# Attention output by channel with values stationary in 64 columns, two heads beside each other, in a three-layer mixer network

## The chip, the cores and the metric

One Trainium2 chip, one of its cores. The metric is the device time of one execution in microseconds (us); 3267.2 us is the median of three runs before the change (3267.18 to 3267.66).

## The reference

`x` is 256 tokens by 2048 channels. Two layers of a first kind are followed by one of a second kind. The change touches the first kind alone:

```
h = rmsnorm(x, g_pre_mix); proj = h @ w_in
y_a = conformer_conv(proj[..., :1024])       # 512 channels: 31 taps, layer norm, silu
y_b = dilated_attention(proj[..., 1024:4096]) # 16 heads of 64 channels
y_c = pool_mixer(proj[..., 4096:])           # 512 channels
y = concat(rms_normalize(y_a), rms_normalize(y_b), rms_normalize(y_c)) * g_mix
x = x + rmsnorm(y @ w_out, g_post_mix)       # then the gated FFN
```

Each attention pattern gives a maximum, a sum and an output; together they are one softmax with a bias of log(count), so a head is `exp(s - max) @ v / sum`, and `y_b` is normed over its 1024 channels.

## The kernel before

**Weights.** They are streamed through a ring of four units of 128x1024 (`WS`, by DMA). ScalarE (ACT) rounds a unit to `WH` (line 855), VectorE (DVE) makes the rest `WL` (line 1473), and TensorE (PE) makes three products per tile (line 2053, the helper `mm`). A unit may be split once TensorE is done with the unit four before it. Twelve products of 512 columns, or 24 of 256, make one unit.

**Units of a layer.** 72 units of the input product (nine chunks of eight, `U_IN1`), then 32 of the output product, then the FFN. Units 0 to 15 and 64 to 71 have channels on the partitions, the others tokens. After a unit's products `mixers_pe(pe, mm, l, u)` (lines 1757 to 1848) puts in the mixers' small products of that unit; `mixers_act` (line 490) and `mixers_dve` (line 1055) do the same in ACT's and DVE's lists. Which step stands at which unit is written out by hand in the tables of lines 100 to 110. Engines work through their lists in order and meet by semaphores. In ACT's list the split of unit u + 4 stands ahead of the mixers of u; in DVE's behind them, except at the last unit of a chunk, where it is ahead, and the evacuation of chunk 8 (line 1483) is also ahead of the mixers of 71.

**Attention.** Heads 0 to 7 run under units 38 to 55, 8 to 15 under 62 to 71. For a pair TensorE makes scores (64 rows each, two heads beside each other); DVE negates with bias (line 1087) and takes the minimum (line 1090); ACT takes exponentials and their sums (line 513); TensorE turns the result by four transposes (line 1835), ACT copies it to `probT` (line 506). The output has `probT` stationary (128x128) and 64 columns of `v_nat` moving: tokens on the partitions, four products a head. After every fourth head DVE divides by the sums (lines 1097, 1102), ACT takes squares with their sums over the free axis (line 528). At unit 72 DVE adds them, ACT takes the root (line 532), DVE norms `y_b` (line 1131), and at 74 TensorE turns it by sixteen transposes (line 1846); ACT and DVE make its high and low halves in `XT` (lines 500, 1067). Unit 72 + kt of the output product needs `XT`'s tile kt; tiles 4 to 11 are the attention's.

**Conv branch.** 31 taps on four tiles by DVE (line 1589), from unit 16; sums over the channels by TensorE with a matrix of ones (`column_sums`, in bank 3, which the scores of odd heads also use): mean at 55, variance at 57, then on ACT root, SiLU table and SiLU (lines 494, 553), square (line 557), then the sums for its norm at 61, whose root is `conv_root_act`. Before SiLU DVE takes the reciprocal of the root (line 1060) and multiplies (line 1062).

**Pool branch.** Four windows on DVE (lines 1624 to 1629), the first ahead of unit 72, the others at 72, 75 and 76; its products at unit 78.

Of the kernel before, what the change touches and what calls it, by code (L numbers as in the profile page):

```python
# [14 lines left out]
P = 128  # L15
# [90 lines left out]
conv_until = lambda u: 0 if u < CONV_FROM else min(11 * (u - CONV_FROM + 1) // 4 if u < 38 else 60 + 4 * (u - 37), 4 * TAPS)  # L106
YB_TURN_AT = YB_LOW_AT = 74
WINDOWS_AT = (71, 72, 75, 76)
POOL_AT, POOL_RMS_AT, POOL_SPLIT_AT = 78, 80, 82
heads_at = lambda table, u: [h for h in range(HEADS) if table[h] == u]  # L110

# [21 lines left out]
def build(nc, a, out, stop=None):  # L133
    with ExitStack() as ctx:  # L134
# [49 lines left out]
        q_nat, k_nat, v_nat = scr(9528, NT, 1024), scr(11576, NT, 1024), scr(13624, NT, 1024)  # L184
# [8 lines left out]
        y_b = q_nat  # L193
        yb_n = k_nat
# [80 lines left out]
        ssb, rmsb, rinvb = SM[:, 84:86], SM[:, 86:88], SM[:, 88:90]  # L275
        ssb4 = SM[:, 140:148].rearrange("p (t g) -> p t g", t=NT)
# [35 lines left out]
        s_S, s_sb, s_nm, s_p, s_ptr, s_pt, s_o, s_rd, s_yb = (sem("s_" + n) for n in "S sb nm p ptr pt o rd yb".split())  # L312
        s_sqr, s_col, s_std, s_rstd, s_ya, s_ycn, s_lna = (sem("s_" + n) for n in "sqr col std rstd ya ycn lna".split())
        s_ssb, s_sbs, s_rb, s_rbi, s_ybn, s_ybt, s_yh, s_yt = (sem("s_" + n) for n in "ssb sbs rb rbi ybn ybt yh yt".split())
# [169 lines left out]
        def conv_root_act(act, l):  # L484

            act.wait_ge(s_rstd, 3 * l + 1)
            act.wait_ge(s_col, 4 * l + 3)
            act.activation(XL[:, 0, :], PS[:, SUM_BANK, 0:S], ACT.Sqrt, scale=1.0 / 512, bias=epsc).then_inc(s_std, 1)

        def mixers_act(act, l, u):  # L490
# [10 lines left out]

            for h in heads_at(TURN_AT, u):
                act.wait_ge(s_ptr, 16 * l + h + 1)
                if h >= 2:
                    act.wait_ge(s_o, 16 * l + h - 1)
                act.activation(probT[:, h % 2, :], PS[:, 6, :], ACT.Copy).then_inc(s_pt, 1)
            for h in heads_at(SCORES_AT, u):
# [11 lines left out]
            for g in [g for g in range(4) if SQUARES_AT[g] == u]:  # L519

                act.wait_ge(s_yb, 4 * l + g + 1)
                if g == 1:
                    act.wait_ge(s_sqr, 9 * l + 6)
                if g >= 2:
                    act.wait_ge(s_ssb, 8 * l + 2 * g - 2)
                for t in range(NT):
                    at = (2 * (g % 2) + t) * 256
                    act.activation(T3[:, at:at + 256], y_b[:, t, 256 * g:256 * g + 256], ACT.Square,
                                   accum_out=ssb4[:, t, g:g + 1]).then_inc(s_ssb, 1)
                if g == 3:  # L530
                    act.wait_ge(s_sbs, l + 1)
                    act.activation(rmsb, ssb, ACT.Sqrt, scale=1.0 / 1024, bias=epsc).then_inc(s_rb, 1)
            if u == MEAN_AT + 1:

                act.wait_ge(s_lna, 3 * l + 1)
                act.wait_ge(s_ssb, 8 * l + 2)
                act.activation(sq, acc, ACT.Square).then_inc(s_sqr, 1)
# [26 lines left out]
            if u == YB_TURN_AT:  # L564
                for i in range(8):
                    if i % 2 == 0:
                        act.wait_ge(s_ybt, 4 * l + i // 2 + 1)
                    y_high(4 + i, PS[:, 4 + i // 2, (i % 2) * S:(i % 2 + 1) * S])
            if u == POOL_AT:
# [6 lines left out]
                act.wait_ge(s_ssb, 8 * l + 8)  # L576
# [273 lines left out]
        def _(act):  # L850
# [108 lines left out]
            for l in range(DEPTH):  # L959
# [6 lines left out]
                for c in range(9):  # L966
# [12 lines left out]
                    if 2 <= c < 8:  # L979
                        n = c - 2  # L980
                        base = IN_BASE[c]
                        dst = (q_nat, k_nat, v_nat)[n % 3]
                        half = n // 3
                        product_done(q, 8 * c + 7)
                        for t in range(NT):
                            ins = act.activation(dst[:, t, half * 512:(half + 1) * 512], PS[:, base + t, :], ACT.Copy,
# [68 lines left out]
        def mixers_dve(dve, l, u):  # L1055
# [36 lines left out]
            for h in heads_at(OUTPUT_AT, u):  # L1092
                if h % 4 == 3:

                    g = h // 4
                    dve.wait_ge(s_o, 16 * l + h + 1)
                    dve.reciprocal(rden[:, 8 * g:8 * g + 8], den[:, 8 * g:8 * g + 8]).then_inc(s_rd, 1)
                    dve.wait_ge(s_rd, 4 * l + g + 1)
                    o = PS[:, 7, :].rearrange("p (h t e) -> p h t e", h=4, t=NT)
                    r = rden[:, 8 * g:8 * g + 8].rearrange("p (h t) -> p h t", t=NT)  # L1100
                    dst = y_b[:, :, 256 * g:256 * g + 256].rearrange("p t (h e) -> p h t e", e=64)
                    dve.tensor_tensor(dst, o, r[:, :, :, None].to_broadcast((P, 4, NT, 64)), ALU.mult).then_inc(s_yb, 1)
# [21 lines left out]
            if u == SQUARES_AT[3]:  # L1124
                dve.wait_ge(s_ssb, 8 * l + 8)
                dve.tensor_reduce(ssb, ssb4, AX, ALU.add).then_inc(s_sbs, 1)
                dve.wait_ge(s_rb, l + 1)
                dve.reciprocal(rinvb, rmsb).then_inc(s_rbi, 1)
                dve.wait_ge(s_rbi, l + 1)
                for t in range(NT):  # L1130
                    dve.tensor_scalar(yb_n[:, t, :], y_b[:, t, :], rinvb[:, t:t + 1], None, ALU.mult).then_inc(s_ybn, 1)
            if u == YB_LOW_AT:
                for i in range(8):
                    y_low(4 + i, 4 + 2 * (i // 2) + 1, PS[:, 4 + i // 2, (i % 2) * S:(i % 2 + 1) * S])
# [334 lines left out]
        def _(dve):  # L1469
# [122 lines left out]
            def rope_half(l, w, half, i):  # L1592
# [3 lines left out]
                v = (q_nat, k_nat)[w][:, :, half * 512:(half + 1) * 512].rearrange("p t (h e) -> p t h e", e=64)  # L1596
# [39 lines left out]
            for l in range(DEPTH):  # L1636
# [30 lines left out]
                pool_window(l, 0)  # L1667
# [89 lines left out]
        def mixers_pe(pe, mm, l, u):  # L1757
# [23 lines left out]
            if u == RMS_AT:  # L1781
                pe.wait_ge(s_std, 3 * l + 1)
                pe.wait_ge(s_sqr, 9 * l + 6)
                column_sums()
            if u in TURN_QK_AT:
                i = TURN_QK_AT.index(u)
                half, src = i // 2, (q_nat, k_nat)[i % 2]
                pe.wait_ge(s_roped, 8 * l + 2 * i + 2)

                if i == 2:  # L1790
                    pe.wait_ge(s_pt, 16 * l + 8)
                    pe.wait_ge(s_yb, 4 * l + 2)
                if i == 3:
                    pe.wait_ge(s_qk, 4 * l + 3)
                for j in range(4):
                    for t in range(NT):
                        b = TURN_QK_BANK[i] + j // 2
                        last = pe.transpose(PS[:, b, (j % 2) * S + t * P:(j % 2) * S + (t + 1) * P],
                                            src[:, t, (4 * half + j) * P:(4 * half + j + 1) * P], ident)
                last.then_inc(s_qkt, 1)  # L1800
            for h in heads_at(OUTPUT_AT, u):
                pe.wait_ge(s_pt, 16 * l + h + 1)
                if h % 8 == 0:

                    pe.wait_ge(s_freeN, N_IN1 * l + 3 * (h // 8) + 3)
                if h % 4 == 0 and h:
                    pe.wait_ge(s_yb, 4 * l + h // 4)
                for t in range(NT):
                    o = PS[:, 7, (h % 4) * 128 + t * 64:(h % 4) * 128 + (t + 1) * 64]
                    for k in range(2):  # L1810
                        last = mm(o, probT[:, h % 2, k * S + t * P:k * S + (t + 1) * P], v_nat[:, k, h * 64:(h + 1) * 64], k == 0, k == 1)
                last.then_inc(s_o, 1)
            for h in heads_at(SCORES_AT, u):
# [4 lines left out]
                if h == 8:  # L1818
                    pe.wait_ge(s_std, 3 * l + 2)
# [18 lines left out]
            if u == YB_TURN_AT:  # L1838

                pe.wait_ge(s_freeT, T_LAYER * (l + 1))  # L1840
# [456 lines left out]
```

## Time and profile before

| | |
|---|---|
| median of three runs | 3267.2 us |
| the profiled execution | 3268.17 us, span 3266.4 us |
| TensorE products | 3243.0 us busy (99%), x16149 |
| VectorE, ScalarE, GpSimd | 62%, 50%, 8% |
| granted TensorE clock, mean | 0.999 |
| HBM | 184 GB/s over the span |

Durations of products are modelled to their end and overlap; the distance between starts is what a product costs. A product of plain f32 shows as two records.

### The profile page before, as it was taken

What the parts mean: (1) busy time and instruction counts of PE and PEld (TensorE: products, weight loads), DVE (VectorE), ACT (ScalarE), POOL (GpSimd) and SP (SyncE); (2) the same over time, 40 slices, a digit from 0 to 9 for tenths busy, and PEclk for the clock granted to TensorE, in tenths of its full rate; (3) what the DMA queues carried; (4) which work ended last, traced back from release to release, by engine and by line L of the source; (5) the groups of instructions that cost most, each with busy time, mean ns of one, the idle gap of its engine ahead of it and who ended that gap; (6) DMA issues with size and microseconds to landing.
All of it is one profiled execution on the core that took longest, in us unless ns stands there. A gap on an engine that the chain in (4) does not pass through costs nothing. (4 is left out here: it accounts for less than half of the span.)

```text
span 3266.4 us, 43477 instructions
## 1 busy us (share of the span) xinstructions
PE 3243.0 (99%) x16149; PEld 2743.3 (84%) x16149; DVE 2030.9 (62%) x2439; ACT 1627.5 (50%) x2037; POOL 263.3 (8%) x180
## 2 busy tenths in 40 slices
PE   9999999999999999999999999999999999999999
PEld 8888888888888988888888888899898888888887
DVE  5886655555444797665555544477665677777544
ACT  5565544444443556554444444465544655555443
POOL 0000011111000000001111100000000122222000
PEclk9999999999999999999999999999999999999999
DMA  7645677777766664567777776645356677777665
GB/s 231 181 136 174 181 205 206 206 206 203 217 193 193 187 180 136 175 180 206 205 206 206 207 212 197 192 152 173 114 161 204 191 219 216 216 218 217 217 192 162
DMA packets 364799, 626.70 MB, mean 192 GB/s; under 512 B 117912, under 2 KB 120445, under 8 KB 364669
## 3 DMA queue, kind: packets, MB, share of 16 engines
q1 hardware_dynamic: 359693, 615.49, 64.1%
q10 hardware_dynamic: 4976, 9.44, 0.8%
q8 instruction: 87, 1.43, 0.2%
q14 instruction: 43, 0.35, 0.0%
HBM read 599.66 MB, written 2.10 MB: 184 GB/s over the span
## 5 line engine op out<-in xcount | busy, mean ns | idle before, releaser
L1473 DVE TENSOR_TENSOR WL<-WS,WH 128x1024 fp32r<-128x1024 f32 x1120 | 1427.2, 1278 | 1092.5 <-ACT WH L855 1091.7
L855 ACT ACTIVATE WH<-WS 128x1024 fp32r<-128x1024 f32 x1120 | 1184.3, 1060 | 1501.1 <-PE PS L2053 1480.5
L2053 PE MATMUL PS<-WH,XT 128*128 128x512 f32 x5952 | 1829.6, 391 | 0.5 <-ACT XT L870 0.5
L2053 PEld LDWEIGHTS PS<-WH,XT 128*128 128x128 f32 x5952 | 1116.7, 188 | 232.9 <-issue 2.4
L2053 PE MATMUL PS<-WL,XT 128*128 128x512 f32 x2976 | 1128.9, 389 | 0.0
L2053 PEld LDWEIGHTS PS<-WL,XT 128*128 128x128 f32 x2976 | 559.0, 188 | 114.1
L2053 PE MATMUL PS<-WH,HT 128*128 128x512 f32 x2112 | 567.8, 389 | 0.0
L2053 PEld LDWEIGHTS PS<-WH,HT 128*128 128x128 f32 x2112 | 396.3, 188 | 82.4 <-DVE WL L1473 0.2
L2053 PE MATMUL PS<-XT,WH 128*128 128x256 f32 x1792 | 336.7, 286 | 2.1 <-ACT XT L870 1.4
L2053 PE MATMUL PS<-WL,HT 128*128 128x512 f32 x1056 | 327.2, 389 | 0.0
L2053 PEld LDWEIGHTS PS<-XT,WH 128*128 128x128 f32 x1792 | 284.2, 193 | 3.8 <-ACT PR L903 1.4
L2053 PE MATMUL PS<-XT,WL 128*128 128x256 f32 x896 | 254.4, 284 | 0.0
L2053 PEld LDWEIGHTS PS<-WL,HT 128*128 128x128 f32 x1056 | 198.2, 188 | 41.2
L1738 POOL COPY T<-T 128x1024 uint16<-128x1024 uint16 x44 | 66.4, 1539 | 1525.1 <-DVE T L1147 1525.1
L2053 PEld LDWEIGHTS PS<-XT,WL 128*128 128x128 f32 x896 | 172.8, 193 | 0.1
L1747 POOL COPY SCR<-SCR 128x1024 uint16<-128x1024 uint16 x44 | 44.6, 1043 | 760.5 <-ACT SCR L804 760.5
L1589 DVE SCALAR_TENSOR_TENSOR SCR<-SCR,PR 128x256 f32<-128x256 f32 x240 | 101.1, 478 | 0.0
L1753 POOL COPY T<-XL 128x1024 uint16<-128x1024 uint16 x44 | 76.5, 1783 | 247.3 <-DMA XL<-SCR 247.3
L1742 POOL COPY T<-XL 128x1024 uint16<-128x1024 uint16 x44 | 75.6, 1764 | 241.0 <-DMA XL<-T 241.0
L2053 PE MATMUL PS<-SCR 128*128 128x64 f32 (+4 forms) x648 | 86.2, 303 | 0.5 <-DVE SCR L1328 0.5
L2053 PEld LDWEIGHTS PS<-SCR 128*128 128x128 f32 (+1 forms) x648 | 77.1, 190 | 9.2 <-issue 3.9
L1421 DVE SCALAR_TENSOR_TENSOR T<-T,C 128x256 f32<-128x256 f32 x176 | 73.4, 478 | 9.2 <-ACT T L811 9.2
(275 smaller groups left out, 1162.6 us busy)
## 6 DMA issues: line engine op xcount, KB each, us to landing
WS<-in_w_in_dram SPq DMA_DIRECT2D x232, 512.0 KB, 3.8
WS<-in_w_gate_dram SPq DMA_DIRECT2D x176, 512.0 KB, 4.4
WS<-in_w_up_dram SPq DMA_DIRECT2D x176, 512.0 KB, 3.9
WS<-in_w_down_dram SPq DMA_DIRECT2D x176, 512.0 KB, 4.4
WS<-in_ffn_up_dram SPq DMA_DIRECT2D x176, 512.0 KB, 4.4
WS<-in_w_out_dram SPq DMA_DIRECT2D x96, 512.0 KB, 4.2
WS<-in_ffn_down_dram SPq DMA_DIRECT2D x88, 512.0 KB, 4.1
T<-in_g_post_mix_dram ACTq DMA_DIRECT2D x4, 512.0 KB, 6.0
```

The source lines that it names most:

```text
L855: act.activation(WH[:, i % RING, :], WS[:, i % RING, :], ACT.Copy).then_inc(s_hi, 1)
L1421: ins = dve.scalar_tensor_tensor(out=f3((T2, T3)[g])[:, n, :], in0=ffn_pad[:, n, k:k + S], scalar=conv_j[:, k, g, n:n + 1], in1=f3((T2, T3 ...
L1473: dve.tensor_tensor(WL[:, i % RING, :], WS[:, i % RING, :], WH[:, i % RING, :].bitcast(F32), ALU.subtract).then_inc(s_lo, 1)
L1589: dve.scalar_tensor_tensor(out=acc[:, n, :], in0=hpad[:, n, j:j + S], scalar=w, in1=acc[:, n, :], op0=ALU.mult, op1=ALU.add).then_inc(s_cv, 1)
L1738: ins = pool.tensor_copy(plane_tok[:, w, :, :], h_words[:, :, :, w])
L1742: ins = pool.tensor_copy(hT_words[:, :, :, w], plane_chan[:, w, :, :])
L1747: ins = pool.tensor_copy(ffn_planes[:, w, :, :], ffn_words[:, :, :, w])
L1753: ins = pool.tensor_copy(pad_words[:, :, :, w], plane_chan[:, w, :, :])
L2053: return pe.matmul(o, w, r, start=start, stop=stop, skip_group_check=True)
```

## The change

The output product is turned round: `v_nat` (128x64) is stationary and all 256 tokens of `probT` move; the even head of a pair writes partitions 0 to 63, the odd one 64 to 127 of one bank. So `y_b` comes out with channels on the partitions (`ybT`), and the turning at unit 74 goes. The inverse sums are spread to 64 columns for each head, turned by two transposes per pair, copied by ACT to a row tile, and DVE multiplies. Squares are taken on that layout, summed over tiles by DVE and over partitions by a product with ones at unit 72; the root's inverse is turned into a row at unit 73. Conv steps move, its last sums go to bank 0, and window 0 moves to unit 72.

```diff
-OUTPUT_AT = [41 + 2 * h for h in range(8)] + [65, 66, 67, 68, 69, 70, 71, 71]
-SQUARES_AT = [48, 61, 69, 72]
+OUTPUT_AT = [43 + 4 * p for p in range(4)] + [65 + 2 * p for p in range(4)]
+SQUARES_AT = [48, 57, 67, 71]
-CONV_FROM, MEAN_AT, VAR_AT, RMS_AT, CONV_HIGH_AT, CONV_LOW_AT = 16, 55, 57, 61, 67, 68
-conv_until = lambda u: ... 60 + 4 * (u - 37), 4 * TAPS)
-YB_TURN_AT = YB_LOW_AT = 74
-WINDOWS_AT = (71, 72, 75, 76)
+CONV_FROM, MEAN_AT, VAR_AT, RMS_AT, CONV_HIGH_AT, CONV_LOW_AT = 16, 58, 60, 64, 68, 69
+conv_until = lambda u: ... 60 + 7 * (u - 37) // 2, 4 * TAPS)
+RMS_BANK = 0
+YB_SUM_AT, YB_ROW_AT = 72, 73
+WINDOWS_AT = (72, 74, 75, 76)
 # mixers_act
+            for p in pairs_at(u):
+                act.wait_ge(s_o, 8 * l + p + 1)
+                act.activation(rden_row, PS[:, 7, S:2 * S], ACT.Copy).then_inc(s_rdr, 1)
             for h in heads_at(TURN_AT, u):
...
+                if h % 2 and h < 8:
+                    act.wait_ge(s_rd, 16 * l + h)
+                    act.activation(rden_wide, rden_of(h // 2), ACT.Copy).then_inc(s_rd, 1)
 # SQUARES_AT
-                for t in range(NT):
-                    act.activation(T3[:, at:at + 256], y_b[:, t, 256 * g:256 * g + 256], ACT.Square,
-                                   accum_out=ssb4[:, t, g:g + 1]).then_inc(s_ssb, 1)
+                act.activation(yb_sq[:, min(g, 1), :], flat(ybT[:, 2 * g:2 * g + 2, :]), ACT.Square).then_inc(s_ssb, 1)
+            if u == YB_SUM_AT:
+                act.wait_ge(s_rb, 4 * l + 1)
+                act.activation(rmsb, PS[:, 6, 0:NT], ACT.Sqrt, scale=1.0 / 1024, bias=epsc).then_inc(s_rb, 1)
 # mixers_dve
-                    dve.tensor_tensor(dst, o, r[:, :, :, None].to_broadcast((P, 4, NT, 64)), ALU.mult).then_inc(s_yb, 1)
+            for h in heads_at(TURN_AT, u):
+                if h % 2:
+                    dve.wait_ge(s_p, 16 * l + h + 1)
+                    dve.reciprocal(rden[:, 2 * h - 2:2 * h + 2], den[:, 2 * h - 2:2 * h + 2]).then_inc(s_rd, 1)
+                    if h >= 8:
+                        dve.wait_ge(s_rd, 16 * l + h)
+                        dve.tensor_copy(rden_wide, rden_of(h // 2)).then_inc(s_rd, 1)
+            for p in pairs_at(u):
+                dve.wait_ge(s_rdr, 8 * l + p + 1)
+                dve.tensor_tensor(ybT[:, p, :], PS[:, 7, 0:S], rden_row, ALU.mult).then_inc(s_yb, 1)
+            for g in range(1, 4):
+                if u == SQUARES_AT[g] + 1:
+                    dve.wait_ge(s_ssb, 4 * l + g + 1)
...
+                    dve.tensor_tensor(yb_sq[:, 0, :], yb_sq[:, 0, :], yb_sq[:, 1, :], ALU.add).then_inc(s_sbs, 1)
+                    if g == 3:
+                        dve.wait_ge(s_sbs, 4 * l + 3)
+                        dve.tensor_tensor(yb_sum, yb_sq[:, 0, 0:S], yb_sq[:, 0, S:2 * S], ALU.add).then_inc(s_sbs, 1)
-                    dve.tensor_scalar(yb_n[:, t, :], y_b[:, t, :], rinvb[:, t:t + 1], None, ALU.mult).then_inc(s_ybn, 1)
+            if u == YB_ROW_AT:
+                dve.wait_ge(s_rb, 4 * l + 2)
+                dve.reciprocal(rinvb, rmsb).then_inc(s_rb, 1)
+                dve.wait_ge(s_rb, 4 * l + 4)
+                for i0, lows in ((0, ()), (2, (0, 1)), (4, (2, 3)), (6, (4, 5, 6, 7))):
+                    two = ybT[:, i0:i0 + 2, :]
+                    dve.tensor_tensor(two, two, PS[:, 7:8, 0:S].to_broadcast((P, 2, S)), ALU.mult).then_inc(s_ybn, 1)
+                    for i in lows:
+                        y_low(4 + i, 4 + i, ybT[:, i, :])
 # mixers_pe
             if u == RMS_AT:
-                pe.wait_ge(s_std, 3 * l + 1)
+                pe.wait_ge(s_freeN, N_IN1 * l + 6)
                 pe.wait_ge(s_sqr, 9 * l + 6)
-                column_sums()
+                column_sums(RMS_BANK)
-                for t in range(NT):
-                    o = PS[:, 7, (h % 4) * 128 + t * 64:(h % 4) * 128 + (t + 1) * 64]
-                    for k in range(2):
-                        last = mm(o, probT[:, h % 2, k * S + t * P:k * S + (t + 1) * P], v_nat[:, k, h * 64:(h + 1) * 64], k == 0, k == 1)
+            for p in pairs_at(u):
...
+                for k in range(2):
+                    for b in range(2):
+                        h = 2 * p + b
+                        mm(PS[64 * b:64 * b + 64, 7, 0:S], v_nat[:, k, h * 64:(h + 1) * 64], probT[:, b, k * S:(k + 1) * S],
+                           k == 0, k == 1)
+                pe.wait_ge(s_rd, 16 * l + 2 * p + 2)
+                for t in range(NT):
+                    last = pe.transpose(PS[:, 7, S + t * P:S + (t + 1) * P], rden_wide[:, t, :, :].rearrange("p h e -> p (h e)"), ident)
                 last.then_inc(s_o, 1)
-                            last = pe.transpose(PS[:, 4 + j, k * S + t * P:k * S + (t + 1) * P], yb_n[:, t, kt * P:(kt + 1) * P], ident)
+            if u == YB_SUM_AT:
+                pe.wait_ge(s_sbs, 4 * (l + 1))
+                for t in range(NT):
+                    last = mm(PS[:, 6, t:t + 1], yb_sum[:, t * P:(t + 1) * P], ones[:, 0:1], True, True)
+                last.then_inc(s_rb, 1)
+            if u == YB_ROW_AT:
+                pe.wait_ge(s_rb, 4 * l + 3)
+                for t in range(NT):
+                    last = pe.transpose(PS[:, 7, t * P:(t + 1) * P], rinvb[:, t:t + 1].to_broadcast((P, P)), ident)
+                last.then_inc(s_rb, 1)
```

The explicit `pool_window(l, 0)` ahead of unit 72 is gone. The lines that begin with `#` here only say where one is. `SCORES_AT` and `TURN_AT` stay as they are.

## Rows read from the trace of the kernel before

**Rows 1.** The page: engines' busy time, and the chain that ended last by engine

```profile
PE 3243.0 (99%) x16149; PEld 2743.3 (84%) x16149; DVE 2030.9 (62%) x2439; ACT 1627.5 (50%) x2037; POOL 263.3 (8%) x180
PE 27%; DVE 0%; issue 0%; ACT 0%; DVEq 0%
```

**Rows 2.** Timeline of PE, layer 0, first half of the heads (start, us, engine, line, what)

```profile
136.49 1.00 PE L2053 MATMUL PS<-SCR 128*128 128x64 f32 x8
...
137.62 0.39 PE L2053 MATMUL PS<-WL,XT 128*128 128x512 f32 x1
...
139.93 0.39 PE L2053 MATMUL PS<-WH,XT 128*128 128x512 f32 x1
140.24 1.13 PE L2053 MATMUL PS<-SCR 64*128 64x256 f32 x8
...
142.04 0.39 PE L2053 MATMUL PS<-WL,XT 128*128 128x512 f32 x1
```

**Rows 3.** Timeline of PE, layer 0, where the mixers make it wait

```profile
188.64 0.70 PE L2053 MATMUL PS<-XL,C 128*128 128x256 f32 x2 [0.28 <-DVE XL L1053]
...
221.03 0.66 PE L1835 MATMUL PS<-C,SCR 128*128 128x128 f32 x4 [0.54 <-ACT SCR L513]
```

**Rows 4.** Timeline of PE, layer 0: variance sums, units 71 to 74, unit 78

```profile
196.48 0.59 PE L2053 MATMUL PS<-XL,C 128*128 128x256 f32 x2
...
251.71 1.89 PE L2053 MATMUL PS<-SCR 128*128 128x64 f32 x16
...
261.69 1.91 PE L1846 MATMUL PS<-C,SCR 128*128 128x128 f32 x16
...
263.90 0.40 PE L2053 MATMUL PS<-WL,XT 128*128 128x512 f32 x1
...
274.37 1.89 PE L2053 MATMUL PS<-SCR 128*128 128x256 f32 x8
```

**Rows 5.** Timeline of ACT, layer 0, variance to the exponentials of head 8

```profile
196.74 1.06 ACT L855 ACTIVATE WH<-WS 128x1024 fp32r<-128x1024 f32 x1 [0.72 <-PE PS L2053]
197.71 0.45 ACT L494 ACTIVATE XL<-PS,SM 128x256 f32<-128x256 f32 x1
...
203.35 2.08 ACT L553 ACTIVATE SCR<-SCR,PR 128x256 f32<-128x256 f32 x4 [2.35 <-DVE SCR L1062]
205.46 1.06 ACT L557 ACTIVATE T<-SCR 128x1024 f32<-128x1024 f32 x1
...
213.27 1.28 ACT L513 ACT_TABLE_LOAD   x1
...
215.55 0.19 ACT L513 ACTIVATION_READ_ACCUMULATOR SCR<-SCR,SM 128x1 f32 x1
```

**Rows 6.** Timeline of DVE, layer 0, between the variance's root and SiLU

```profile
200.31 1.75 DVE L1060 RECIPROCAL XL<-XL 128x256 f32<-128x256 f32 x1
202.09 1.23 DVE L1062 TENSOR_TENSOR SCR<-SCR,XL 128x1024 f32<-128x1024 f32 x1
```

**Rows 7.** Timeline of DVE, layer 0, from unit 71 to the last window

```profile
254.19 1.22 DVE L1483 TENSOR_TENSOR SCR<-PS,PR 128x1024 f32<-128x1024 f32 x1
...
256.16 1.28 DVE L1624 TENSOR_TENSOR SCR<-SCR 128x1084 f32<-128x1084 f32 x1
...
261.60 0.99 DVE L1624 TENSOR_TENSOR SCR<-SCR 128x807 f32<-128x807 f32 x1
...
264.56 3.22 DVE L1067 SCALAR_TENSOR_TENSOR XT<-PS,PR,XT 128x256 fp32r<-128x256 f32 x8
267.70 2.35 DVE L1473 TENSOR_TENSOR WL<-WS,WH 128x1024 fp32r<-128x1024 f32 x2
...
273.56 0.42 DVE L1629 TENSOR_TENSOR SCR<-SCR 128x256 f32<-128x256 f32 x1
```

**Rows 8.** Groups by line, whole span: sums of tiles and taps (busy us, mean ns)

```profile
L1051 DVE TENSOR_TENSOR XL<-T 128x512 f32<-128x512 f32 x7 | 4.8, 691 | 10.3 <-ACT T L537 4.2 <-ACT T L578 4.1 <-ACT T L557 1.9
...
L1589 DVE SCALAR_TENSOR_TENSOR SCR<-SCR,PR 128x256 f32<-128x256 f32 x240 | 101.1, 478 | 0.0
```

More of the change, by code:

```diff
@@ L183, in build @@
         ycT = scr(8504, 4, S)
-        q_nat, k_nat, v_nat = scr(9528, NT, 1024), scr(11576, NT, 1024), scr(13624, NT, 1024)
+        q_nat, k_nat = ([scr(at + 1024 * half, NT, 512) for half in range(2)] for at in (9528, 11576))
+        v_nat = scr(13624, NT, 1024)
         qT = scr(15672, 8, S)
@@ L487, in conv_root_act @@
             act.wait_ge(s_col, 4 * l + 3)
-            act.activation(XL[:, 0, :], PS[:, SUM_BANK, 0:S], ACT.Sqrt, scale=1.0 / 512, bias=epsc).then_inc(s_std, 1)
+            act.activation(XL[:, 0, :], PS[:, RMS_BANK, 0:S], ACT.Sqrt, scale=1.0 / 512, bias=epsc).then_inc(s_std, 1)
         def mixers_act(act, l, u):
@@ L981, in _ @@
                         base = IN_BASE[c]
-                        dst = (q_nat, k_nat, v_nat)[n % 3]
                         half = n // 3
+                        dst = (q_nat[half], k_nat[half], v_nat[:, :, half * 512:(half + 1) * 512])[n % 3]
                         product_done(q, 8 * c + 7)
                         for t in range(NT):
-                            ins = act.activation(dst[:, t, half * 512:(half + 1) * 512], PS[:, base + t, :], ACT.Copy,
+                            ins = act.activation(dst[:, t, :], PS[:, base + t, :], ACT.Copy,
                                                  scale=(rinv8 if n % 3 == 0 else rinv)[:, t:t + 1])
@@ L1595, in rope_half @@
                 dve.wait_ge(s_freeN, N_IN1 * l + n + 1)
[L1596 removed]
+                v = (q_nat, k_nat)[w][half].rearrange("p t (h e) -> p t h e", e=64)
                 t1, t2 = v[:, :, :, 0:8], v[:, :, :, 8:16]
@@ L1798, in mixers_pe @@
                         last = pe.transpose(PS[:, b, (j % 2) * S + t * P:(j % 2) * S + (t + 1) * P],
-                                            src[:, t, (4 * half + j) * P:(4 * half + j + 1) * P], ident)
+                                            src[:, t, j * P:(j + 1) * P], ident)
                 last.then_inc(s_qkt, 1)
[L1801 to L1807, printed above, removed]
+            for p in pairs_at(u):
+                pe.wait_ge(s_pt, 16 * l + 2 * p + 2)
+                if p % 4 == 0:
+                    pe.wait_ge(s_freeN, N_IN1 * l + 3 * (p // 4) + 3)
+                if p:
+                    pe.wait_ge(s_yb, 8 * l + p)
+                for k in range(2):
[4 more added lines that the diff above has]
+                pe.wait_ge(s_rd, 16 * l + 2 * p + 2)
                 for t in range(NT):
-                    o = PS[:, 7, (h % 4) * 128 + t * 64:(h % 4) * 128 + (t + 1) * 64]
-                    for k in range(2):
-                        last = mm(o, probT[:, h % 2, k * S + t * P:k * S + (t + 1) * P], v_nat[:, k, h * 64:(h + 1) * 64], k == 0, k == 1)
+                    last = pe.transpose(PS[:, 7, S + t * P:S + (t + 1) * P], rden_wide[:, t, :, :].rearrange("p h e -> p (h e)"), ident)
                 last.then_inc(s_o, 1)
```

73 lines of the change are left out of this document (22 added, 51 removed).

## The prediction, made before the change was run

> **What bounds the kernel now.** I read the busy shares and the chain that ended last first: TensorE is busy 99% of the span and the chain is almost wholly its own [rows 1]. So time changes here only by what TensorE streams and by where it waits; VectorE (DVE) and ScalarE (ACT) count only where TensorE stands behind them. Then I read TensorE's timeline around the mixers. Weight products of 512 columns follow each other at 0.227 us: units 72 to 74 run from the end of the sixteen small products (251.71 + 1.79) to 261.69, 2.73 us each, twelve products each [rows 4]. Whatever is put between units is added in full. A layer's mixers make TensorE wait twice: 0.28 us before the mean's column sums and 0.54 us before the turning of head 9 [rows 3]. Last, I read ACT and DVE through two stretches whose order the change alters: variance to head 8, and what follows unit 71.
>
> **What leaves TensorE, per layer.** One head's output is eight records of 64 columns. From its start at 136.49 to the second weight product after it (137.62), less the 0.227 of the one between, it costs 0.90 us; a second head in the same row adds 1.89 - 1.00 = 0.89 [rows 2, 4]. Sixteen heads: 14.2. The turning of the normed output: sixteen transposes, 263.90 - 261.69 less two products, 1.75, so 0.11 each [rows 4]. Together 16.0 us.
>
> **What comes.** A pair of heads becomes four products of 64 stationary columns and 256 moving ones, then two transposes. No row shows column halves in use. The nearest row is the scores: four products of 256 columns with 64 rows each, two beside each other. Scores plus four transposes cost 142.04 - 139.93 less two products = 1.65, less 0.44 of transposes = 1.21 [rows 2]. That they run in twos is seen against the pooling product, whose eight records of 256 columns on the whole array take 1.89 us where the scores' eight take 1.13 [rows 2, 4]: a pace of (1.89 - 0.38)/7 = 0.216 a record, so 0.86 of the 1.21 is four steps of 0.216 and 0.35 is both changes of the array's shape. The lower end is this (1.21), the upper is eight steps in turn (1.73 + 0.35 = 2.08); I take 1.21, since two heads stand beside each other as there, only by columns. With two transposes, 1.43 a pair, 11.4 for eight. The norm's sum is two products of one column, four records bound by their weight loads like the 64-column ones, (1.89 - 1.00)/8 = 0.11 each: 0.45; the row of inverses is two transposes, 0.22. In all 12.1. TensorE's own work falls by **3.9 us** a layer.
>
> The Trainium skill (TensorEngine Tiling, Key Properties) says different tiles load and multiply in parallel, and that a change of mode drains the engine; the rows agree for row halves, with 0.35 us for the two changes.
>
> **Waits that go.** The mean moves from 55 to 58 and the taps thin out, so the 0.28 goes. The 0.54 at head 9 goes because something longer precedes it. Minus 0.8.
>
> **A wait at the turning of head 8 (unit 63).** The variance moves from unit 57 to 60, the scores of head 8 stay at 62 and its turning at 63. ACT runs its list in order, so head 8's exponentials now stand behind the conv's whole SiLU step at 61. Let V be the start of the variance sums. In the old trace V = 196.48 [rows 4]; ACT's split ends V+1.3 and its root V+1.7 [rows 5]. DVE's split of unit 64 ends V+2.6 (1.22 after ACT's), then, with no rope there now, reciprocal 1.75 and multiply 1.23 [rows 6]: V+5.5. SiLU 2.08 and square 1.06: V+8.7. Table load 1.28 and its dummy 0.2, split 1.0: V+11.2. Then the load of the exponential table to the last read-out, 215.74 - 213.27 = 2.5: V+13.7 [rows 5]. TensorE is there at V + 0.44 (sums) + 2.72 + 2.72 + 1.26 (scores) + 2.72 = V+9.86. Wait: **3.9 us**. Queued behind it are all later units; the further Sqrt load at 64 (now in the middle of the exponentials, and one load back) falls into ACT's slack: from V+13.7 a split 1.0, two evacuations of 512 elements 1.3, the copy of head 8's turned rows 0.6, head 9's exponentials 1.1; then Sqrt load and root 1.7, split 1.0, a copy 0.6, Exp load and head 10's exponentials 2.5: V+23.5. TensorE needs them at V + 13.7 + 0.44 + 2.72 + 0.44 + 1.65 + 2.72 + 1.43 = V+23.1. I take that 0.4 as nought, within the rounding of ten parts, and keep it for the range.
>
> **Waits after unit 71.** Let T be its end (251.71 before). DVE is in the evacuation of the last chunk until 255.41, T+3.7 [rows 7]; only then comes pair 7's multiply, 0.42, then ACT's square of 512 elements, 0.6 (between 0.45 for 256 and 1.06 for 1024 [rows 5]), DVE's two adds 0.69 and 0.42 [rows 7, 8]: T+6.0 with hand-overs. TensorE has done the pair and unit 72 at T+4.15 and waits for these sums: **1.9**. Before, unit 72's norm work had two units of cover. Sums to T+6.5, unit 73 to T+9.2. DVE meanwhile splits (T+7.2) and does window 0, now moved behind unit 71, 2.2 us (1.28 + two of 0.42), and the reciprocal: T+9.55. TensorE waits **0.4**, makes the row, T+9.8. DVE then has four multiplies of 0.69 in place and eight low halves (3.22 in the old row) with ACT's high halves between: from T+10.15 to about T+15.95. Units 76 and 77 start at T+15.3 and T+18.0 and find their halves and splits. But DVE still owes four splits and three windows. Old: from 267.78 to 273.98, 6.2 us for three splits and two windows; one split (1.22) and window 1 (1.9) more make 9.3: T+25.3 [rows 7]. The pooling product stands after unit 78, T+9.8 + 5 x 2.72 = T+23.4: **1.9**. Before it had 0.4 us to spare (273.98 against 274.37 [rows 4, 7]).
>
> Restarting after a wait costs about 0.1 more (0.70 against 0.59 for two sum records [rows 3, 4]); two waits more a layer: 0.2.
>
> **Costed at nothing.** Row copies and wide inverses on ACT (0.4 each), the wide copies on DVE, eight small multiplies for four large ones, squares on ACT: they lie under units of 2.7 us; in the first half TensorE takes 3.6 us a unit with its inserts against DVE's 3.5 (3.5 taps at 0.42, a split 1.22, half a pair of score steps 0.69, small ones 0.15 [rows 8]), so if that cover goes, each costs its length. The taps are the same number, spread wider. No DMA, no SP or GpSimd work is moved. Tiles moved in memory cost nothing.
>
> **Sum** per layer: -3.9 - 0.8 + 3.9 + 1.9 + 0.4 + 1.9 + 0.2 = +3.6, two layers +7.2. The profiled execution took 3268.2 (span 3266.4), so 3275.4 against itself; the median of the runs is 1.0 lower: **3274.4 us**.
>
> **Rivals.**
> **A.** *The column halves run in turn.* Each pair costs 0.86 more; the last pair's is swallowed by the wait at unit 72. 7 x 0.86 x 2 = +12.0: 3286.4. Against it: row halves run beside each other. For it: no row shows two streams over all 128 rows. That would also be the change not doing what it says. Chance 0.12.
> **B.** *Weight loads show.* Both halves take all rows, so the next load may not pass the running product. A 128-column load paces the 64-column records at 0.11; half is 0.056, eight a pair 0.45: 7 x 0.45 x 2 = +6.3, 3280.7. The Trainium skill (TensorE: Matmul & The Clock Gate, Part 3) has this rule: loads pass running products only when the row group differs. 0.05.
> **C.** *The waits are hidden and it is faster.* The place is ACT's list: the chain from V would have to end by V+9.86 (not 13.7), and that from T by T+4.15 (not 6.0), the windows by T+23.4. Then only -3.9 - 0.8 stays: -9.4, **3257.8**. Against it: all durations are read, only their hand-overs are mine. 0.12.
> **D.** *One of the two groups of waits is hidden, the other not.* With the wait at head 8 alone -4.7 + 3.9 + 0.1, times two: 3265.8; with those after unit 71 alone 3266.6. 0.19.
> **E.** *The clock falls in the 3.9 us wait.* The granted clock was 1.00 throughout, but no TensorE gap that long is in the mixers. If one unit after it went at 1.2 GHz, it is 2.7 us more a layer: 3279.8. 0.04.
> The main case has 0.48, and by its own bounds 3270 to 3278.
>
> **Numbers.** About 0.2%, 6.5 us, can be told from no change. Slower by more is above 3273.7: A, B, E and somewhat over half of the main case, 0.50. Faster is below 3260.7: C, 0.12. The rest 0.38. The range 3264 to 3287 takes in all cases but C and the upper edge of A.
>
> **What would show it.** TensorE idle of some 3.9 us before head 8's transposes in both layers; idle before the one-column sums, the row's transposes and the pooling product; pairs whose eight records start two by two 0.216 apart. Wrong: records of a pair one after the other (A), or no idle in these places (C).

## The result, and the profile after

The changed kernel took **3280.26 us** (median of 6 runs, 3278.95 to 3280.9) against 3267.73 for the kernel before, measured beside it: ratio 1.0038, 95% interval 1.0028 to 1.0048. It is slower, by 12.5 us. I had predicted 3274.4 with a range of 3264 to 3287: the direction and the range held, but the loss is 5.3 us larger than the 7.2 that I had worked out.

The page of the changed kernel, to be read against [rows 1]:

```profile
PE 3240.4 (99%) x16033; PEld 2727.2 (83%) x16033; DVE 2042.3 (62%) x2473; ACT 1638.3 (50%) x2041; POOL 264.0 (8%) x180
```

TensorE has 116 instructions fewer and is busy for 2.6 us less, and the whole takes 12.5 us longer. The page cannot say why: TensorE, DVE and ACT have the shares that they had. The list of TensorE's waits over the whole span does (what waited <- what released it: us in all, times, longest):

```profile
PE PS L1849 <- ACT SCR L525: 7.1, 2, 3.6
...
PE PS L2067 <- DVE SCR L1115: 3.3, 2, 1.7
PE PS L1808 <- DVE SCR L1106: 2.8, 2, 1.4
PE PS L2067 <- issue: 2.7, 2, 1.4
```

The same list of the kernel before has one of these, the first, and small:

```profile
PE PS L1835 <- ACT SCR L513: 1.1, 2, 0.6
```

All come in twos, once a layer. (The list has other waits too, outside these mixers and nearly alike in both kernels.) TensorE's timeline in layer 0 has them in place; the columns are start, duration, instruction, and in brackets the idle time before it and its releaser:

```profile
185.37 1.08 PE L2067 MATMUL PS<-SCR 128*64 128x256 f32 x8
186.39 0.44 PE L1825 MATMUL PS<-C,SCR 128*128 128x128 f32 x2
...
190.98 1.06 PE L1808 MATMUL PS<-C,SCR 128*128 128x128 f32 x8 [1.40 <-DVE SCR L1106]
...
217.81 1.12 PE L1849 MATMUL PS<-C,SCR 128*128 128x128 f32 x4 [3.58 <-ACT SCR L525]
...
260.99 0.61 PE L2067 MATMUL PS<-C,SCR 128*128 128x1 f32 x4 [1.66 <-DVE SCR L1115]
...
264.32 0.43 PE L1861 MATMUL PS<-C,SM 128*128 128x128 f32 x2
...
279.79 1.97 PE L2067 MATMUL PS<-SCR 128*128 128x256 f32 x8 [1.42 <-issue]
```

The first line is a pair of heads: eight records of 64 columns, starting at 185.37, .38, .64, .65, .86, .86, 186.07 and .08, so two by two, 0.27 after the first step and 0.216 after the others. The waits before head 8's turning (3.58), the norm's sums (1.66) and the pooling product (1.42) are the predicted ones; the 1.40 before unit 56's turning of Q (eight transposes, records from 190.98) is not in my sum at all. For the pooling product the view names no releaser ("issue"), but DVE's last window ends at 279.69, 0.10 before it:

```profile
279.27 0.42 DVE L1640 TENSOR_TENSOR SCR<-SCR 128x256 f32<-128x256 f32 x1
```

The second thing missing from my sum shows in the table by stage. Its columns are the stretch, its length, the busy time of PE, PEld, DVE, ACT and POOL with their instructions, PEclk (the granted clock as a share of 2.4 GHz), the DMA share and GB/s:

```profile
126.00:215.00 89.00, 86.84 (x433) 67.11 (x432) 79.25 (x143) 56.58 (x96) 0.00 (x0) 1.00 0.52 149
215.00:217.80 2.80, 0.00 (x0) 0.00 (x0) 1.61 (x2) 2.77 (x7) 0.00 (x0) 0.78 0.04 5
217.80:220.00 2.20, 2.19 (x10) 2.19 (x11) 1.26 (x2) 2.20 (x4) 0.00 (x0) 0.50 0.82 232
220.00:224.00 4.00, 4.00 (x21) 3.84 (x20) 1.25 (x2) 1.43 (x5) 0.00 (x0) 0.58 0.44 131
224.00:290.00 66.00, 62.91 (x397) 52.78 (x396) 51.71 (x80) 42.52 (x78) 0.00 (x0) 1.00 0.43 128
```

During the 3.58 us of idleness the clock falls to 0.50 (1.2 GHz) and comes back near 223.4. Unit 64's products of 256 columns then follow each other at 0.21 us instead of 0.12.

**The account of layer 0**, from the first scores to the pooling's column sums: 154.92 us before (126.64 to 281.56), 160.95 after (126.11 to 287.06), +6.03. What stands between the weight products is 4.40 longer and the 600 weight products themselves are 1.63 longer. The 4.40 are: TensorE's own inserts -4.02, the old waits and their restarts -1.14, new idle time +8.06 (1.40 + 3.58 + 1.66 + 1.42), slow restarts behind it and a late row of inverses +1.50. Layer 1 takes 161.20, +6.28. The two layers make 12.3 of the measured 12.5.

### The profile page after: what moved, and what is told of

Its sections match the earlier page's. It is cut to its first block and busy times, and to the rows that moved or that the text cites. A ratio compares the mean times of both kernels' runs of the same rounds, so it can differ in the third digit from the quotient of the medians.

```text
span 3278.5 us, 43289 instructions
## 1 busy us (share of the span) xinstructions
PE 3240.4 (99%) x16033; PEld 2727.2 (83%) x16033; DVE 2042.3 (62%) x2473; ACT 1638.3 (50%) x2041; POOL 264.0 (8%) x180
## 5 line engine op out<-in xcount | busy, mean ns | idle before, releaser
L2067 PE MATMUL PS<-SCR 128*128 128x128 f32 (+4 forms) x520 | 72.2, 343 | 3.2 <-issue 2.7
L2067 PEld LDWEIGHTS PS<-SCR 128*128 128x128 f32 (+2 forms) x520 | 52.4, 176 | 18.2 <-issue 10.9
```

The costliest lines, as they stand in the source:

```text
L2067: return pe.matmul(o, w, r, start=start, stop=stop, skip_group_check=True)
```

## The experiments

Two theories stood at the start. **Theory 1:** the attention's new form is cheaper on TensorE, as costed; the loss comes from where the conv branch and the norm now stand in DVE's and ACT's lists, and from the clock that falls in the longest wait. **The rival:** column halves do not really run beside each other, or cost more than they seem to.

**Halves in turn.** The two loops over halves and blocks of rows swapped, so that one head's products come wholly before the other's:

```
-                for k in range(2):
-                    for b in range(2):
+                for b in range(2):
+                    for k in range(2):
```

> The changed kernel, but the two products of one head come before the two of the other, so neighbours use the same 64 columns. Theory 1 (column halves run beside each other, the loss is in waits and the clock): the starts of a pair's eight records no longer come in twos; if half of them still overlap at the change of head, a pair goes from 1.39 us to about 1.8 to 2.25, and the whole from 3280.3 to 3286 to 3292. Rival (the halves never overlap for real and the pairs of starts in the trace are only how it is drawn): nothing moves, 3280 within 1.

Measured 3280.03 us (one run). The pair's row in the timeline:

```profile
186.11 1.09 PE L2067 MATMUL PS<-SCR 128*64 128x256 f32 x8
```

Still 1.09 for the eight, and 1.39 with its transposes; the records start at 186.11/.12, .37/.39, .59/.60 and .81/.82. The program's order makes no difference here. Two readings were left: the halves keep queues of their own, or the two records of one product pair up by themselves, halves or not.

**Same half.** Both heads' outputs written to the same 64 columns, so that the odd head falls on the even one and half of the output is left out:

```
-                        mm(PS[64 * b:64 * b + 64, 7, 0:S], v_nat...
+                        mm(PS[0:64, 7, 0:S], v_nat...
```

> The changed kernel with both heads of a pair written to the same 64 columns (partitions 0 to 63): the odd head's output falls on the even one's and partitions 64 to 127 are not computed, so this part of the result is left out; instructions, sizes and order are the same. Theory 1 (the two column halves run beside each other, each with its own queue, whatever the order of the program): with one half only the eight records go in turn, 0.216 apart; a pair rises from 1.39 to about 2.25, the total by up to 12 (3286 to 3292). Theory 2 (the two records of one product pair up by themselves, the other half has no part in it): starts still in twos, pair 1.39, total 3280.

Measured 3290.0 us (one run).

```profile
143.31 1.94 PE L2067 MATMUL PS<-SCR 128*64 128x256 f32 x8
```

With one half only, the records start one by one (188.02, .29, .50, .72, .94, 189.15, .37, .58) and the pair costs 2.24 instead of 1.39. So it is the two halves that run beside each other, and that is worth 0.85 a pair. The whole rises by 9.7 and not by the 13.6 of sixteen pairs, for TensorE now comes later to its waits: the 1.40 before unit 56 is gone and the 1.66 before the norm's sums is 0.79. The rival fell.

**Filled waits.** TensorE given dummy products to do in its waits before head 8's turning (four) and before the norm's sums (two):

```
+                for _ in range(4 if h == 8 else 0):
+                    mm(PS[:, 7, :], ident, C[:, 0:CHUNK], True, True)
...
+                pe.wait_ge(s_freeT, T_LAYER * (l + 1))
+                for _ in range(2):
+                    mm(PS[:, 4, :], ident, C[:, 0:CHUNK], True, True)
```

> The changed kernel, with four products of 512 f32 columns (0.86 us each, 3.4) put before the wait for head 8's exponentials and two (1.7) before the wait for the norm's sums at unit 72; their results are used by nobody. The waits end when they did, TensorE is only busy in them. Theory 1 with the clock as a part of its own: the granted clock stays 1.00 in all of the mixers, and the time falls by what half clock cost, 3280.3 to about 3275.5 (3274.5 to 3276.5). Rival (the waits alone, the clock costs nothing that the wait did not): 3280 to 3281.

Measured 3276.98 us (7 runs, 3276.39 to 3278.33), ratio to the kernel before 1.0029 (1.0017 to 1.004).

```profile
217.00:220.00 3.00, 2.90 (x20) 2.08 (x20) 1.13 (x1) 3.00 (x8) 0.00 (x0) 1.00 0.57 175
220.00:224.00 4.00, 4.00 (x33) 3.29 (x32) 2.35 (x5) 2.99 (x7) 0.00 (x0) 1.00 0.43 131
```

The clock stays at 1.00 in both layers and 3.3 us come back, though head 8's turning starts no earlier (217.94, against 217.81). So the lower clock cost at least that, over both layers and behind both waits; the run does not tell the two waits apart. It is less than the 5 or so expected, for a wait of 0.42 (0.58 with its restart) that the slower clock had covered shows before head 10's turning: ACT is late there with its tables, the 0.4 that my sum took as nought. To the same mark, layer 0 takes 159.06 us here, and its weight products 115.96 instead of 117.84.

**Conv branch back.** Mean, variance and root sums at their old units, the taps dense again, the root's bank and the two waits that go with them as before; the attention's new form and its norm stay:

```
-CONV_FROM, MEAN_AT, VAR_AT, RMS_AT, CONV_HIGH_AT, CONV_LOW_AT = 16, 58, 60, 64, 68, 69
-... else 60 + 7 * (u - 37) // 2 ...
-RMS_BANK = 0
+CONV_FROM, MEAN_AT, VAR_AT, RMS_AT, CONV_HIGH_AT, CONV_LOW_AT = 16, 55, 57, 61, 67, 68
+... else 60 + 4 * (u - 37) ...
+RMS_BANK = SUM_BANK
...
```

> The changed kernel with the conv branch put back: mean, variance and last sums at units 55, 57 and 61 in bank 3, taps as dense as before, halves at 67 and 68. Theory 1: the wait at unit 56 (1.4 a layer) and that of 3.6 before head 8's turning go, with the half clock behind it; a wait of about 0.5 at head 9's turning and 0.3 at the mean return; 3280.3 falls to 3267.5 (3266 to 3270). Rival (the products by channel, not the order of ACT's list, cost the time): less than 2 us is won.

Measured 3269.98 us (10 runs, 3268.59 to 3270.77), ratio 1.0005 (0.9996 to 1.0015): no difference from the kernel before that can be told.

```profile
186.91 0.70 PE L2067 MATMUL PS<-XL,C 128*128 128x256 f32 x2 [1.20 <-DVE XL L1058]
...
219.72 0.66 PE L1849 MATMUL PS<-C,SCR 128*128 128x128 f32 x4 [0.55 <-ACT SCR L525]
...
255.42 0.61 PE L2067 MATMUL PS<-C,SCR 128*128 128x1 f32 x4 [1.66 <-DVE SCR L1115]
...
275.79 1.96 PE L2067 MATMUL PS<-SCR 128*128 128x256 f32 x8 [1.47 <-issue]
```

The two waits of the moved conv branch (units 56 and 63) are gone, with the half clock behind the second, and with them 10.3 us, nearly the whole loss. The old waits are back, that at the mean larger than in [rows 3] (1.20 for 0.28), and those of the norm and the pooling are untouched: 4.9 us of idleness in all, 4.1 more than in [rows 3], which eat the 4.0 saved.

**The conv branch alone.** The counterpart: the kernel before, with only the conv branch moved as the change moves it, its sixteen heads of 64 moving columns untouched. The squares of heads 4 to 7 move as well, since they share a tile with the conv branch:

```
-SQUARES_AT = [48, 61, 69, 72]
-CONV_FROM, MEAN_AT, VAR_AT, RMS_AT, CONV_HIGH_AT, CONV_LOW_AT = 16, 55, 57, 61, 67, 68
+SQUARES_AT = [48, 65, 69, 72]
+CONV_FROM, MEAN_AT, VAR_AT, RMS_AT, CONV_HIGH_AT, CONV_LOW_AT = 16, 58, 60, 64, 68, 69
...
```

> The kernel before, with only the conv branch moved as the change moves it (mean 58, variance 60, last sums 64 in bank 0, taps thinner, halves 68 and 69; its squares of heads 4 to 7 at unit 65 instead of 61, since they share a tile). Theory 1: a wait of about 3.5 before head 8's turning in each layer and half clock behind it, the old waits of 0.3 and 0.5 gone: 3267.7 rises by 2 x 2.9 + about 4 for the clock, to 3277 (3273 to 3280). Rival (the long wait needs the new products): within 1.5 of 3267.7.

Measured 3279.86 us (5 runs, 3279.63 to 3280.66), ratio 1.0038 (1.0024 to 1.0052): as much as the whole change.

```profile
192.63 1.06 PE L1798 MATMUL PS<-C,SCR 128*128 128x128 f32 x8 [1.32 <-DVE SCR L1102]
...
219.42 1.12 PE L1835 MATMUL PS<-C,SCR 128*128 128x128 f32 x4 [3.53 <-ACT SCR L513]
220.19 0.56 PE L2053 MATMUL PS<-XT,WH 128*128 128x256 f32 x1
```

The same two waits, of 1.32 and 3.53, and in layer 0 the same slow products behind the second. So these belong to the moved conv branch, not to the attention's new form. In layer 1 the wait is as long (3.54), and yet the clock does not fall, as the stretch behind it in the table by stage shows; the second line is from TensorE's timeline:

```profile
1284.80:1288.00 3.20, 3.13 (x27) 3.13 (x28) 2.17 (x3) 2.59 (x5) 0.00 (x0) 1.00 0.48 159
...
1295.15 0.66 PE L1835 MATMUL PS<-C,SCR 128*128 128x128 f32 x4 [0.98 <-ACT SCR L513]
```

There TensorE, faster, waits 0.98 before head 10's turning instead (0.38 in layer 0); from the first scores to the pooling's column sums the layer takes 160.19, against 162.07 in layer 0 and 154.92 before. The attention with its norm is worth nothing net that can be told in either setting (3280.26 against 3279.86, 3269.98 against 3268.12): with the conv branch moved its 4 us a layer go in the waits behind unit 71, with the conv branch back in these and in the longer one at the mean.

**Norm later**, and **both**. To take away the waits behind unit 71, everything of the norm and the pooling one unit later, first in the changed kernel, then with the conv branch back as well:

```
-YB_SUM_AT, YB_ROW_AT = 72, 73
-WINDOWS_AT = (72, 74, 75, 76)
-POOL_AT, POOL_RMS_AT, POOL_SPLIT_AT = 78, 80, 82
+YB_SUM_AT, YB_ROW_AT = 73, 74
+WINDOWS_AT = (72, 73, 75, 76)
+POOL_AT, POOL_RMS_AT, POOL_SPLIT_AT = 79, 81, 83
```

> The changed kernel with the norm of the attention one unit later (sum at 73, row at 74, window 1 at 73) and the pool's products, sums and split at 79, 81 and 83. Theory 1: the waits at unit 72 (1.7) and 78 (1.4) go in both layers, and the half clock behind unit 72 in layer 1; 3280.3 falls by 7 to 9 us, to 3271 to 3274. Rival (those waits only move to units 76 to 79 because DVE has more work there than cover): 3278 or more.

> Both of the last two: conv branch as before the change, norm and pool one unit later. Theory 1: only TensorE's own saving stays, 4.2 us a layer, with waits like those of the kernel before (0.8 a layer); 3267.7 - 8.4 = 3259.3 (3258 to 3262), faster than both kernels. Rival (DVE in units 72 to 80 or the products themselves): 3266 or more.

Measured 3288.95 us (4 runs, 3287.64 to 3290.48), ratio 1.0066 (1.005 to 1.0083), and 3274.54 us (10 runs, 3273.28 to 3277.53), ratio 1.0023 (1.0014 to 1.0033). Both are misses, and bad ones: the rivals' figures (3278 or more, 3266 or more) came true. The first is 8.7 us slower than the changed kernel: its waits before the norm's sums and the pooling product are gone, two others of 2.02 and 2.22 have come, and the clock fell behind each of these in both layers, as here behind the 2.02:

```profile
266.30:270.00 3.70, 3.65 (x11) 2.96 (x12) 3.18 (x7) 2.11 (x5) 0.00 (x0) 0.58 0.26 103
```

What these waits are is seen in the second one's timelines of TensorE, then of DVE:

```profile
256.05 0.50 PE L2067 MATMUL PS<-C,SCR 128*128 128x1 f32 x4
...
261.45 0.43 PE L1861 MATMUL PS<-C,SM 128*128 128x128 f32 x2 [2.02 <-DVE SM L1139]
...
290.82 0.73 PE L2067 MATMUL PS<-WH,XT 128*128 128x512 f32 x2 [2.22 <-DVE XT L1072]
```

```profile
259.41 1.00 DVE L1635 TENSOR_TENSOR SCR<-SCR 128x807 f32<-128x807 f32 x1
260.44 0.42 DVE L1638 TENSOR_TENSOR SCR<-SCR 128x256 f32<-128x256 f32 x1
260.89 0.42 DVE L1640 TENSOR_TENSOR SCR<-SCR 128x256 f32<-128x256 f32 x1
261.24 0.16 DVE L1139 RECIPROCAL SM<-SM 128x2 f32<-128x2 f32 x1
```

The waits at the sums and before the pooling product did go. But I had put window 1 ahead of the norm's reciprocal on DVE, so the row of inverses, 0.43 us of work, waits 2.02 us behind a window of 1.9; and the pooling's splits, one unit later, miss their due time at unit 84 by 2.2. A step moved by a unit takes its place in three engines' lists, and I had only looked at TensorE's.

**Window in the wait.** So DVE's order was changed instead of TensorE's: from the run with the conv branch back, the taps a little earlier, pair 7's multiply ahead of the last chunk's evacuation, and window 1 in the time in which DVE waits for the row of inverses. The second of the two has the norm's sums at 73 and its row at 74 besides:

```
-... 11 * (u - CONV_FROM + 1) // 4 if u < 38 else 60 + 4 * (u - 37) ...
+... 3 * (u - CONV_FROM + 1) if u < 38 else 66 + 29 * (u - 37) // 8 ...
...
+                    if c == 8:
+                        mixers_dve(dve, l, 8 * c + 7)
                     if c in (1, 8):
                         evac_scaled(2 * l, q, 8 * c + 7, ...)
...
                 dve.reciprocal(rinvb, rmsb).then_inc(s_rb, 1)
+                meanwhile()
...
-                    mixers_dve(dve, l, u)
+                    mixers_dve(dve, l, u, lambda: pool_window(l, 1))
```

> Conv branch back at its old places (as in e3), and DVE's list changed in three places: the first half of the conv's taps goes three a unit instead of 2.75 and the second half a little thinner, so that they still end at unit 53 but with DVE less behind; pair 7's multiply stands before the evacuation of the last chunk instead of behind it; window 1 stands in the 2.0 us that DVE waits for the row of inverses, instead of behind unit 74. Theory 1 (waits on DVE's list are what is left of the loss): against e3 (3270.0) the wait at the mean goes (1.2), that at the norm's sums shrinks from 1.66 to about 1.05, that before the pooling product goes (1.4): 3.2 a layer, 3263.5, range 3260 to 3266, below the kernel before. Theory 2 (the waits at the norm and the pooling come from ACT or from TensorE's own queue, DVE's order does not matter): 3268 or more, idle times of 1.6 and 1.4 stay.

> As e7, and the norm's sums at unit 73 and its row at unit 74 (the pooling product stays at 78). Theory 1: the sums then find DVE's adds done (no idle, 1.05 less than e7), the row at 74 finds the reciprocal done (DVE has it about 0.5 us before), DVE starts the multiplies behind window 1 at about 1.2 us after the row, and the pooling product waits about 0.4: 0.6 a layer less than e7, 3262, range 3259 to 3265; no half-clock stretch in the mixers. Theory 2 (moving the sums later only moves the wait on, as it did in the run with everything one unit later): 3265 or more, idle at the row or before the pooling product of 1 us or more.

Measured 3266.29 us (10 runs, 3265.36 to 3268.02), ratio 0.9995 (0.9986 to 1.0004), and 3265.99 us (11 runs, 3265.57 to 3267.55), ratio 0.9994 (0.9984 to 1.0003). The order of DVE's list matters (3.7 us less than with the conv branch back alone), but less than I had expected: both lie just above their ranges, and neither can be told from the kernel before. In the second one:

```profile
255.96 0.50 PE L2071 MATMUL PS<-C,SCR 128*128 128x1 f32 x4
...
272.91 1.32 PE L2071 MATMUL PS<-SCR 128*128 128x256 f32 x5 [1.69 <-issue]
```

The sums wait for nothing now, but what was gained has moved on to the windows before the pooling product, 1.69, where the first of the two had 0.51. That is what the second theory of this run says.

**Windows before splits**, then **windows in a row.** The taps end at unit 52 instead of 53, and windows 2 and 3 go ahead of splits of weights that are due only units later. The diff is the second run's, against the last of the runs above; the first has the split of unit 77 behind the multiplies too, ahead of window 2:

```
-... else 66 + 29 * (u - 37) // 8 ...
+... else 66 + 4 * (u - 37) ...
-WINDOWS_AT = (72, None, 75, 76)
+WINDOWS_AT = (72, None, None, 74)
...
                     split(q, u + RING)
+                    if u == 74:
+                        pool_window(l, 2)
```

> As e9 (3266.0), with two changes of DVE's order: the conv's taps end one unit earlier (4 a unit in the second half, unit 52), and the splits of units 77 and 78 stand behind the multiplies and beside windows 2 and 3, so that the windows end before unit 78's work is due; the splits have three units of room. Theory 1 (what is left of the loss is idle time of TensorE behind DVE's order): of e9's idle times (0.79 at the mean, 0.55 before head 9, 0.38 before unit 76, 1.69 before the pooling product) only the 0.55 and at most 0.2 others stay: 2.7 a layer less, 3260.6, range 3259 to 3263, faster than the kernel before by 0.15 to 0.27%. Theory 2 (the splits then come late for the weight products): idle before units 77 to 79 takes the place of the wait before the pooling product, 3265 or more.

> As e10 (3262.7), whose one new idle time was 1.71 before unit 77, whose split I had taken from the front of the multiplies: the split of unit 77 stands again where it was in e9, that of unit 78 before windows 2 and 3, that of unit 79 behind them. Theory 1 (each of TensorE's waits left is an order of DVE's list, and there is an order that meets all due times): 0.55 before head 9 stays, about 0.2 before unit 76, nothing before 77, up to 0.3 before the pooling product; 1.3 a layer less, 3260.2, range 3259 to 3262, faster than the kernel before by over 0.2%. Theory 2 (DVE has simply too much work between the row and the pooling product): a wait of 1 or more before the pooling product or unit 78, total 3262 or more.

Measured 3262.74 us (11 runs, 3262.34 to 3264.19), ratio 0.9985 (0.9976 to 0.9994), with one new wait:

```profile
265.54 0.73 PE L2075 MATMUL PS<-WH,XT 128*128 128x512 f32 x2 [1.71 <-DVE WL L1485]
```

and then **3259.78 us** (9 runs, 3259.4 to 3261.41), ratio **0.9975** (0.9965 to 0.9985), as forecast: faster than both kernels, by 8.2 us than the one before and by 20.5 than the changed one. TensorE in layer 0, at the places where the mixers made it wait in one run or another:

```profile
185.67 0.60 PE L2073 MATMUL PS<-XL,C 128*128 128x256 f32 x2
...
218.40 0.66 PE L1855 MATMUL PS<-C,SCR 128*128 128x128 f32 x4 [0.55 <-ACT SCR L525]
...
255.00 0.50 PE L2073 MATMUL PS<-C,SCR 128*128 128x1 f32 x4
...
261.82 0.70 PE L2073 MATMUL PS<-WH,XT 128*128 128x512 f32 x2 [0.39 <-DVE XT L1072]
...
270.07 1.89 PE L2073 MATMUL PS<-SCR 128*128 128x256 f32 x8
```

Two waits are left, 0.94 us in all, nearly as in [rows 3] (0.82), so here the saving on TensorE comes through: to the same mark 150.77 us against 154.92, 4.15 a layer, 8.3 in two, 8.2 measured. DVE does the same work as in the changed kernel (2040.7 us busy, 2473 instructions); only its order differs. The new order of DVE's list was not run with the attention's old form. In the kernel before, the mixers' waits and their restarts are 1.14 us a layer, so taking them all away could give 2.3 of the 8.2; the rest needs the new form.

## Why the prediction was right, and where it was short

Its steps, layer 0, predicted and measured:

| step | predicted | measured |
|---|---|---|
| TensorE's own inserts | -3.9 | -4.0 |
| a pair with two transposes | 1.43 | 1.39 |
| waits that go | -0.8 | -0.8, and 0.3 of slow restarts |
| before head 8's turning | 3.9 | 3.58 |
| before the norm's sums | 1.9 | 1.66, and 0.26 of restart |
| the row of inverses | 0.4 | 0.09 |
| before the pooling product | 1.9 | 1.42, and 0.23 of restart |
| before unit 56's turning of Q | 0 | 1.40, and 0.19 of restart |
| restart of head 8's turning | 0.2, for all restarts | 0.73, half of it the clock's |
| clock at half | 0 | 1.6, and that half |

**The column halves** were costed from the row halves of the scores, and that holds to 0.04 us: eight records in four steps, 0.216 apart after the first, and 1.39 with the transposes, where eight steps in turn make 2.24 (the same-half run). Rival A had them in turn, and rival B had weight loads that show, 3280.7; the trace has neither. Here both halves use all rows, and nothing of a load shows beside the 0.216. The Trainium skill's rule named for B (TensorE: Matmul & The Clock Gate, Part 3) lets a load pass a running product only when the row group differs. The trace doesn't bear that out for column halves.

In the halves-in-turn run records start in twos 0.013 us apart, although the program has the four of one head ahead of the four of the other. The records don't name their head; that the two of a step belong to different halves follows from the same-half run, where none start together. So the order across the halves is not the program's. The same Part of the Trainium skill says that products start and end strictly in program order. By this run that does not hold across column halves.

**The wait at head 8** came by the chain that I had added up. ACT's timeline, whose V is 204.18:

```profile
209.72 2.08 ACT L559 ACTIVATE SCR<-SCR,PR 128x256 f32<-128x256 f32 x4 [1.05 <-DVE SCR L1067]
211.83 1.06 ACT L563 ACTIVATE T<-SCR 128x1024 f32<-128x1024 f32 x1
212.91 1.28 ACT L503 ACT_TABLE_LOAD   x1
...
215.37 1.28 ACT L525 ACT_TABLE_LOAD   x1
...
217.57 0.19 ACT L525 ACTIVATION_READ_ACCUMULATOR SCR<-SCR,SM 128x1 f32 x1
```

It ends at V+13.6, where I had V+13.7. Both groups of waits stood, so rivals C and D fell as well.

**The step that failed first** is the one called "costed at nothing", where I set DVE's 3.5 us a unit against TensorE's 3.6 and let all small work lie under it. The average holds (DVE is busy 93% of the time from 126 to 190 us), the due time doesn't. DVE in the changed kernel, before unit 56:

```profile
187.70 1.21 DVE L1484 TENSOR_TENSOR WL<-WS,WH 128x1024 fp32r<-128x1024 f32 x1
188.83 1.66 DVE L1600 SCALAR_TENSOR_TENSOR SCR<-SCR,PR 128x256 f32<-128x256 f32 x4
190.41 0.42 DVE L1106 TENSOR_TENSOR SCR<-PS,SCR 128x256 f32<-128x256 f32 x1
```

Pair 3's multiply, whose inputs ACT had ready at 188.3, stands behind a split and four taps, 2.9 us, which the thinner taps now bring into this unit; and TensorE's turning of the next Q waits for the multiply, since it writes over the same bank. The run with the conv branch alone has the same wait, so it is the taps' new places and not the pairs.

**The second** is the clock, rival E. I wrote that a fall of the clock in the 3.9 us wait would make it 3279.8 and gave it 0.04, since no gap that long was in the mixers before. It fell in both layers. That the trace of before showed no such fall was no evidence against it, because it had no such wait to show.

**Behind unit 71** each size was within 0.5 us.

**How the sum came out.** The two terms that I had at nothing cost 3.6 us a layer: 1.6 at unit 56 and 2.0 for the clock, for which rival E had 2.7. The other terms came out about 1.2 smaller than predicted: the new waits with their restarts 0.7, the old ones with theirs 0.3, TensorE's own work 0.1. So the layer lost 6.0 and not 3.6. That the measured time lies inside my range is in part luck, for the errors partly cancel; that it lies near E's 3279.8, and near B's 3280.7, is chance.

One reading of mine was too bold: the chain that ended last in [rows 1] covers 27% of the span, all of it TensorE's. That TensorE bounds the rest stands on its 99% busy share.

## What to carry to other kernels

Take TensorE's saving only after every list of the engines around it has been read against its due times: here 4 us a layer of real saving showed in the time only when DVE did the same instructions in another order. An average load below the bound is no cover for one instruction that TensorE waits for; ask what stands directly ahead of it in its own engine's list. And price a long wait of TensorE with what follows it: behind waits of some 3.5 us before head 8's turning the next microseconds ran at half the clock in nine of ten layers profiled.

## What the runs showed of the hardware that I had not expected

- Two halves of TensorE's array by columns take their records beside each other whatever the order of the program (1.39 us a pair in both orders, 2.24 with one half used).
- The granted clock fell to 0.50 during an idle time of 3.58 us and came back only 2.9 us (layer 1) to 5.6 us (layer 0) after work had begun again. It did not fall behind the 3.54 us of layer 1 in the run with the conv branch alone. It fell behind shorter waits too, but not behind all: in the changed kernel behind the 1.66 us before the norm's sums in layer 1 and not in layer 0, with the conv branch back the other way round; behind 2.02 us in both layers with the norm later, and in neither with the conv branch back as well. What tells these apart stays open. The stretch with the conv branch back, in that run's table by stage, then the same one in layer 1:

```profile
255.00:262.00 7.00, 6.58 (x25) 5.31 (x26) 4.90 (x8) 1.82 (x5) 0.00 (x0) 0.76 0.27 83
1310.00:1318.00 8.00, 6.33 (x35) 4.73 (x32) 6.34 (x8) 3.08 (x5) 0.00 (x0) 1.00 0.47 138
```

- With four dummy products of 512 columns in the wait before head 8's turning and two in that before the norm's sums, the granted clock stayed at 1.00 in both layers.
